# Last stage of a transformer block on Trainium2: three of eight final scalings moved to ScalarE and GpSimd

## What was changed

Tiles 1, 3 and 5 get their final scaling in two instructions: ScalarE copies `x` with the inverse root as its scale, and GpSimd multiplies that by the gain in place. VectorE still takes the inverse of these tiles and skips the rest. There are four result places instead of two, and the stores stay in the order of the tiles.

```diff
-        result = [flat[:, i * D:(i + 1) * D] for i in range(2)]
-        gain = flat[:, 2 * D:3 * D]
-        square = flat[:, 3 * D:4 * D]
+        result = [flat[:, i * D:(i + 1) * D] for i in range(4)]
+        gain = flat[:, 4 * D:5 * D]
+        square = flat[:, 5 * D:6 * D]
+        shared = (1, 3, 5)
...
             @block.gpsimd
...
+                pool.wait_ge(gain_in, 16)
+                for n, u in enumerate(shared):
+                    pool.wait_ge(halfway, n + 1)
+                    pool.tensor_tensor(result[u % 4], result[u % 4], gain, ALU.mult).then_inc(ready_pool, 1)
...
             @block.vector
...
                         dve.reciprocal(stat[:, u, 3:4], stat[:, u, 2:3]).then_inc(inverse, 1)
+                        if u in shared:
+                            continue
                         dve.wait_ge(inverse, u + 1)
-                        if u >= 2:
-                            dve.wait_ge(stored[u % 2], 16 * (u // 2))
-                        dve.scalar_tensor_tensor(out=result[u % 2], in0=k.x[:, u, :], scalar=stat[:, u, 3:4], in1=gain,
+                        if u >= 4:
+                            dve.wait_ge(stored[u % 4], 16 * (u // 4))
+                        dve.scalar_tensor_tensor(out=result[u % 4], in0=k.x[:, u, :], scalar=stat[:, u, 3:4], in1=gain,
                                                  op0=ALU.mult, op1=ALU.mult).then_inc(ready, 1)
...
             @block.scalar
...
                         act.activation(stat[:, t - 1, 2:3], stat[:, t - 1, 1:2], ACT.Sqrt).then_inc(root, 1)
+                    u = t - 2
+                    if u in shared:
+                        act.wait_ge(inverse, u + 1)
+                        if u >= 4:
+                            act.wait_ge(stored[u % 4], 16 * (u // 4))
+                        act.activation(result[u % 4], k.x[:, u, :], ACT.Copy, scale=stat[:, u, 3:4]).then_inc(halfway, 1)
...
             @block.sync
...
-                    sp.wait_ge(ready, t + 1)
-                    sp.dma_start(k.out[t * P:(t + 1) * P, :], result[t % 2]).then_inc(stored[t % 2], 16)
-                for i in range(2):
-                    sp.wait_ge(stored[i], 16 * (TT // 2))
+                    others = sum(1 for u in shared if u <= t)
+                    if t in shared:
+                        sp.wait_ge(ready_pool, others)
+                    else:
+                        sp.wait_ge(ready, t + 1 - others)
+                    sp.dma_start(k.out[t * P:(t + 1) * P, :], result[t % 4]).then_inc(stored[t % 4], 16)
+                for i in range(4):
+                    sp.wait_ge(stored[i], 16 * (TT // 4))
```

More of the change, by code:

```diff
@@ L2823, in combine @@
         gathered = [[st.sem(f"y_in{i}_{j}") for j in range(TOP_K)] for i in range(SLOTS_Y)]
-        stored = [st.sem(f"out_stored{i}") for i in range(2)]
-        added, squared, variance, root, inverse, ready = (
-            st.sem("c_" + n) for n in "added squared variance root inverse ready".split())
+        stored = [st.sem(f"out_stored{i}") for i in range(4)]
+        added, squared, variance, root, inverse, ready, halfway, ready_pool = (
+            st.sem("c_" + n) for n in "added squared variance root inverse ready halfway ready_pool".split())
         with st.block() as block:
```

## What the kernel has to compute

```python
def rms_norm(x, gain):
    xf = x.astype(f32)
    y = xf * lax.rsqrt(jnp.mean(xf * xf, axis=-1, keepdims=True) + RMS_EPS)
    return (y * gain.astype(f32)).astype(x.dtype)

def reference(x, mem, ...):
    ...
        x = x + jnp.concatenate([y_m, y_s, y_a], axis=-1) @ w_out[l]
        x = x + memory_cross_attention(...)
        x = x + hier_moe(rms_norm(x, norm_ffn[l]), ...)
    return rms_norm(x, final_norm)      # x is 1024 tokens x 1024, float32
```

## Where the time went without the edit

| what | value |
| --- | --- |
| time, median of 3 runs | 1686.12 us (1685.61 to 1691.62) |
| the profiled execution: its time, its span | 1684.22 us, 1682.0 us |
| busy share of the span: PE, DVE, ACT, POOL | 88%, 65%, 47%, 11% |
| last stage, first DMA issue to end of span | 1637.99 to 1682.0 us |
| DVE busy in 1646 to 1654, 1654 to 1662, 1662 to 1670, 1670 to 1678 us | 7.72, 7.72, 7.57, 6.59 us of 8 |
| ACT busy in the same stretches | 5.01, 2.48, 2.33, 1.60 us |
| POOL busy in the same stretches | 6.17, 4.90, 0.00, 0.00 us |
| DMA rate in the same stretches | 370, 391, 356, 197 GB/s |

### One profiled run, no edit

One profiled execution on the slowest core, in us unless ns is written; L12 is line 12 of the kernel. 1 busy time (PEld: TensorE's weight loads), 2 busy tenths in 40 slices (PEclk: granted clock), 3 DMA queues, 4 the chain that ended last, 5 costly groups with the idle time before them and its releaser, 6 DMA issues. The chain is left out here.

```text
span 1682.0 us, 23151 instructions
## 1 busy us (share of the span) xinstructions
PE 1474.5 (88%) x8650; PEld 1217.1 (72%) x8650; DVE 1095.6 (65%) x1726; ACT 792.6 (47%) x1237; POOL 182.7 (11%) x150
## 2 busy tenths in 40 slices
PE   3988997869995898999989946999999999999960
PEld 3878785857772787988878835888787778778740
DVE  4224747788665744611563346889889888988947
ACT  4110004347672533511453215777777777777722
POOL 0000001120003320000000000111112112211103
PEclk9999999879996898999999976999999999999985
DMA  5112002324100501500700135999999999999927
GB/s 196 51 60 88 4 1 36 78 79 161 51 5 4 195 6 52 188 13 0 300 18 38 43 124 208 394 399 399 397 397 400 398 397 399 399 397 397 400 116 304
DMA packets 136336, 319.17 MB, mean 190 GB/s; under 512 B 8824, under 2 KB 27064, under 8 KB 135856
## 3 DMA queue, kind: packets, MB, share of 16 engines
q1 hardware_dynamic: 128512, 290.22, 46.1%
q0 software_dynamic: 7744, 27.86, 4.7%
HBM read 281.62 MB, written 35.85 MB: 189 GB/s over the span
## 5 line engine op out<-in xcount | busy, mean ns | idle before, releaser
L2594 DVE TENSOR_TENSOR gate_low<-raw_gate,gate_high 128x2048 fp32r<-128x2048 f32 x64 | 143.8, 2288 | 38.2 <-ACT gate_high L2553 38.2
L2594 DVE TENSOR_TENSOR down_low<-yT,down_high 128x2048 fp32r<-128x2048 f32 x64 | 143.8, 2288 | 32.5 <-ACT down_high L2553 32.5
L2553 ACT ACTIVATE down_high<-yT 128x2048 fp32r<-128x2048 f32 x64 | 119.1, 1908 | 83.1 <-DMA yT<-in_expert_w_down 83.1
L2553 ACT ACTIVATE gate_high<-raw_gate 128x2048 fp32r<-128x2048 f32 x64 | 119.0, 1908 | 66.7 <-DMA raw_gate<-in_expert_w_gu 37.9
L2594 DVE TENSOR_TENSOR up_low<-raw_up,up_high 128x2048 fp32r<-128x2048 f32 x64 | 143.4, 2281 | 1.3 <-ACT up_high L2553 1.3
L2553 ACT ACTIVATE up_high<-raw_up 128x2048 fp32r<-128x2048 f32 x64 | 119.1, 1909 | 20.9 <-DMA raw_up<-in_expert_w_gu 20.9
L96 PE MATMUL down_bank<-down_high,hidden_high 128*128 128x512 f32 x256 | 104.2, 407 | 8.1 <-DVE down_low L2594 8.1
L96 PE MATMUL gate_bank<-gate_high,block_high 128*128 128x512 f32 x256 | 105.0, 410 | 6.5 <-DVE block_low L2600 3.8
L96 PE MATMUL up_bank<-up_high,block_high 128*128 128x512 f32 x256 | 103.6, 405 | 0.0
L97 PE MATMUL gate_bank<-gate_low,block_high 128*128 128x512 f32 x256 | 102.2, 399 | 0.0
L98 PE MATMUL gate_bank<-gate_high,block_low 128*128 128x512 f32 x256 | 102.2, 399 | 0.0
(11 more groups left out here) (445 smaller groups left out, 3588.3 us busy)
## 6 DMA issues: line engine op xcount, KB each, us to landing
raw_gate<-in_expert_w_gu SPq DMA_DIRECT2D x32, 2048.0 KB, 11.8
raw_up<-in_expert_w_gu SPq DMA_DIRECT2D x32, 2048.0 KB, 11.0
yT<-in_expert_w_down SPq DMA_DIRECT2D x32, 2048.0 KB, 11.8
y_dram<-yT SPq DMA_DIRECT2D x32, 512.0 KB, 11.3
y_dram<-y_zero SPq DMA_DIRECT2D x1, 8192.0 KB, 34.1
mix_chunks<-in_w_in SPq DMA_DIRECT2D x3, 2048.0 KB, 7.8
mix_out_weights<-in_xattn_w_kv SPq DMA_DIRECT2D x6, 1024.0 KB, 5.5
yT<-in_x SPq DMA_DIRECT2D x8, 512.0 KB, 5.7
```

The lines of the kernel that those rows point to most:

```text
L2553: act.activation(half_of(k.parts[part][0], half).bitcast(F32R), half_of(k.raw[part], half), ACT.Copy)\
L2594: dve.tensor_tensor(half_of(k.parts[part][1], half).bitcast(F32R), half_of(k.raw[part], half), half_of(k.parts[part][0], half), ALU.subtra ...
```

## On the chip

The edit hardly moved the run time (+0.23%).

The changed kernel takes 1691.37 us (median of 20 runs, 1687.98 to 1697.39), the kernel before 1687.15 us (median of 20 runs, 1681.81 to 1692.76). The ratio is 1.0023, with a 95% interval of 1.0012 to 1.0034: slower by about 3.9 us by the ratio (the two medians are 4.2 us apart), less than half a per cent. The 1686.12 us given for the kernel before is the median of its first 3 runs.

A forecast was written before the change was run, and what follows sets the result against it. VectorE was taken to bound the last stage after the first gathers; of its 3.8 us gain most was not delivered, as in-order stores ended near 1680.8 instead of 1681.7. About 0.9 us less gave 1685.3 us, between 1682.6 and 1688.2.

The forecast's parts named there:

- what bounds the stage and what is taken off: Last stage: VectorE bounds it after the first gathers land; three scalings (3.84 us) and two result-place waits (1.42 us) go.
- VectorE ends near 1674.6: End of last stage, after tile 7's square, root and scaling: VectorE ends there instead of 1678.41, 3.8 us earlier.
- the contention: Rival, last stage: SBUF contention makes GpSimd's multiplications 5 us instead of 2.5, tile 5's store waits, 1689 us; no separate chance.
- the stores: End of last stage: tiles 5, 6, 7 start together from 1675.3; 3.9 us plus estimated 1.5 to begin, ending near 1680.8.

## Review

### Why the prediction was wrong: it let VectorE and GpSimd work side by side

**The cause.** The changed kernel is 0.23% slower because, while GpSimd multiplies a tile by the gain, a VectorE instruction with both tensor inputs in SBUF stands still. It did so three times, for 2.83, 1.84 and 1.89 us (4.11, 3.12 and 3.17 us long instead of 1.28), 6.56 us together, on the engine that bounds the last stage. With GpSimd's multiplication left out and all else kept, these instructions took 1.28 us again and the kernel was 0.9977 (0.9957 to 0.9997) of the time before; with it the kernel was 1.0023 (1.0012 to 1.0034). With VectorE's gain read from PSUM, so that it had one input in SBUF, the same instructions took 1.28 us beside the same multiplications; an addition with two inputs in SBUF waited in their place (2.91 and 1.93 us).

**What was forecast.** 1685.3 us, between 1682.6 and 1688.2, within half a per cent with a chance of 0.97. The measured 1691.37 us is within half a per cent of the time before, but outside the range and on the other side: 3.9 us slower where about 0.9 us less was forecast. That the change would stay within half a per cent was right.

**Right: what bounds the stage and what is taken off.** VectorE does bound it, and three scalings of 1.28 us (3.84 us) and two waits for a result place (1.42 us) did go. Four result places without the sharing shortened the stage, from its first DMA issue to the end of the span, from 44.0 to 42.8 us. With GpSimd's multiplication left out, VectorE ended 3.4 us earlier within the stage; the forecast was 3.8. It allowed 4.4 us from tile 7's additions to VectorE's end, and there the wait for tile 7's square, 1.08 us, had room. It took no wait for a gathered row into account, as a gather lands in 6.4 us in the median; with the multiplication left out, one addition did wait 0.59 us for its row.

**Wrong: the step "VectorE ends near 1674.6".** The forecast took the savings off VectorE and priced at nothing what GpSimd's multiplication does to VectorE's own instructions. VectorE ended at 1680.39, not 3.8 us earlier than before but later. Counted from the start of the stage, its end is accounted for by 6.56 us of standing, less 3.84 of scalings, less 1.42 of waits, plus 1.08 of waiting for tile 7's square: 2.38 us later. Measured were 42.79 - 40.42 = 2.37 us.

**Half seen: the contention.** The prediction named that the two engines slow each other as its strongest way to the other side, but priced it as GpSimd's multiplication growing from 2.5 to 5 us, which gave 1689 us. GpSimd took 2.36 to 2.60 us. It was VectorE that waited, and what it loses moves everything behind it in its order. So neither the 1689 us of this rival nor the range, which ended at 1688.2, allowed for enough.

**Right in kind, a little small: the stores.** Those of tiles 5, 6 and 7 were forecast to start together behind tile 5's multiplication, 5.5 us before the end; they did, 6.26 us before it. Of the 5.5 us, 1.5 was an estimate for the beginning of a store that no row shows. With GpSimd multiplying at the same moments but nobody waiting for it, the stage was 46.7 us instead of 48.0. By these two profiled executions the waiting stores are 1.3 us of the 4.0 us by which the stage grew, and what the standing of VectorE leaves after the savings is the rest.

**The trace before the change could have told it.** Four passages of it, each a pair of the two engines; L1664 multiplies by a tensor in PSUM (`jf`), L1860 adds one in PSUM (`mix_out_p`), and L1836 and L1823 have both inputs in SBUF:

```profile
525.53 1.28 POOL L1617 TENSOR_TENSOR mixers_ring<-mixers_ring 128x512 f32<-128x512 f32 x1
...
526.28 0.68 DVE L1664 TENSOR_TENSOR yT<-yT,jf 128x512 f32<-128x512 f32 x1
...
556.00 2.38 POOL L1768 TENSOR_TENSOR attn_squares<-yT 128x512 f32<-128x512 f32 x1 [5.33 <-PE attn_sums L1913]
557.40 1.52 DVE L1836 SCALAR_TENSOR_TENSOR mix_out_wlow<-mix_out_weights,vec,mix_out_whigh 128x512 fp32r<-128x512 f32 x1
...
561.52 1.21 DVE L1823 TENSOR_TENSOR mix_out_tlow<-yT,mix_out_thigh 128x1024 fp32r<-128x1024 f32 x1
561.71 1.93 POOL L1768 TENSOR_TENSOR attn_squares<-yT 128x512 f32<-128x512 f32 x1 [1.32 <-PE attn_sums L1913]
...
576.85 1.04 POOL L1768 TENSOR_TENSOR attn_squares<-yT 128x512 f32<-128x512 f32 x1 [11.84 <-PE attn_sums L1913]
...
576.88 0.69 DVE L1860 TENSOR_TENSOR x_residual<-x_residual,mix_out_p 128x512 f32<-128x512 f32 x1
```

Beside a VectorE instruction with one input in PSUM both keep their time (0.68 and 0.69 us for VectorE, 1.04 us for GpSimd's squares). Beside one with two inputs in SBUF that started first (at 561.52), the same squares took 1.93 us and ended 0.91 us after VectorE. And VectorE's instruction at 557.40, which starts while the squares are running, took 1.52 us; the median of its eight is 0.74 us. So either engine can be the one that waits. The prediction took GpSimd's price from a group's mean and did not look at what ran beside it.

The Trainium skill, "SBUF — State Buffer", section "Who interferes with whom", states this pattern: a VectorE instruction with two SBUF inputs contends with a GpSimd instruction that reads SBUF, as its second input comes through the shared read interface. By the same section, one with at most one SBUF input, outside the 2-port modes, does not contend. This case's traces agree: 3.12 to 4.11 us with two SBUF inputs, 1.28 us with one. The same page of the Trainium skill, section "SBUF: two separate sides", says that the shared ports are an exclusive lock: whichever of the two starts first has them for its whole instruction, and the other is blocked. The 1.08 to 1.10 us left to do after GpSimd's end, of 1.28, agree with the lock. In one of the three pairs the recorded starts do not agree with the order: VectorE's is 0.65 us before GpSimd's, and yet VectorE waited.

### What to carry to other kernels

Before handing elementwise work from VectorE to GpSimd, count which VectorE instructions will run beside it and where their tensor inputs lie. Here 3.84 us handed over cost 6.56 us of standing still, as these instructions had two inputs in SBUF. With the gain in PSUM the scalings no longer waited, but the additions behind two of them did, as they have two inputs in SBUF; the kernel could then not be told from the one before the change (ratio 1.0006, 0.9988 to 1.0025). Search the trace for a place where both engines already overlap, and compare lengths by the place of the inputs. When the moved piece is the last but a few in an order of stores, count also the stores that gather behind it: three together needed 6.3 us to the end where one alone needed 3.6.

### What had not been expected of the hardware

- Three times a scaling of VectorE was lengthened beside a multiplication of GpSimd. In the first of these pairs, VectorE's scaling is recorded as starting 0.65 us before GpSimd's multiplication (1659.06 against 1659.71), and yet it was VectorE that waited until GpSimd's end plus 1.10 us. GpSimd was still issuing its last gather until 1659.70, with ScalarE's copy done since 1658.50. The same happened when GpSimd multiplied into a place that nobody read (1659.32 against 1659.99, again 4.11 us). The recorded starts do not tell which engine goes first; when GpSimd took hold of SBUF was not measured.
- GpSimd waits as well, but briefly: its multiplication took 2.51 and 2.60 us where it began 0.31 and 0.40 us before the end of a VectorE instruction with two inputs in SBUF, and 2.35 us beside one with the gain in PSUM.
- The gathers that GpSimd issues did not disturb VectorE's instructions with two inputs in SBUF: additions beside them stayed at 1.28 us.
- Putting one input in PSUM cost VectorE nothing in length (mean 1.281 us against 1.285 us from SBUF).
